# Own tokens' products between the k-steps of the first weight tiles, in a hybrid RWKV-7 / attention layer on eight cores

## The chip, the cores and the metric

The program runs on the 8 cores of one Trainium2 chip, the same code on each, with no exchange between them. The metric is the device time of the slowest core in microseconds (us). Each core answers for 64 of the 512 tokens ("own tokens"), and sees them at the end of a window of 512 tokens that is padded with zeros in front.

## The reference

One layer of a hybrid decoder, in float32, with SEQ 512 and D_MODEL 2048. Cut to what is computed:

```python
u = rmsnorm(h, norm_mix)
z = u @ w_in                                  # r k v | xw xa xg | fq fk fv ff
z_rw = z_rw + (z_prev - z_rw) * mu_shift      # token shift
y_rw = rwkv7_mixer(z_rw, ...)                 # 16 heads of 64, a recurrence over the tokens
y_fox = fox_mixer(fq, fk, fv, ff + b_f, ...)  # 16 heads of 64, attention with forget gates
h = h + concat([y_rw, y_fox]) @ w_out
h = h + square(relu(rmsnorm(h, norm_mlp) @ w_ff1)) @ w_ff2
gate = sigmoid(rmsnorm(h, norm_ple) @ w_ple_gate)
h = h + gate * (p @ w_ple_proj)
return rmsnorm(h, norm_final)
```

Keys and values are needed of all 512 tokens of the window; r, fq and the gate inputs xg only of the own tokens.

## The kernel before

**Two kinds of projection.** The columns of w_in that only own tokens need (r, xg, fq: 2208 columns) make w_first, 16 chunks of 128 rows and 1104 KB each. For each chunk, `first products` multiply the 64 own tokens' activations (x_near, which also holds the token before each) with it: 8 matmuls, of which the profile shows two records each, into banks 0 to 3 over all 16 chunks (lines 562 to 573). The other columns make 34 weight tiles (w_tiles) of 2048 rows by 128 columns: xwa, ff, then k, v, fk and fv of eight head pairs. A weight tile has 16 k-steps of 128 rows. It is loaded in two halves of 8 k-steps ("units", 512 KB) into a ring of three (w_raw). ScalarE makes the high part of a half (w_hi, line 965), POOL the low part (w_lo, line 1519), and TensorE multiplies three times in each k-step: high by high, high by low, low by high (lines 840 to 842), 128 by 512 each.

**The k-step as a clock.** After the three matmuls of k-step n (0 to 543) TensorE calls `side(n)`, which issues the side work that a table puts at n. ScalarE and VectorE run through the same n. `pre(n)` holds work done once. `features(i, n)` makes the inputs of the recurrence of head pair i from k-step 48 on (FEATURES), 25 steps long. `algebra(i, n)` does the chunked recurrence of pair i, for pair 0 from k-step 79 on. `fox(i, n)` is the attention of pair i, from k-step 113 on. Each engine works its list strictly in order, so an instruction waiting at its head holds all those behind it.

**The start in the kernel before.** SyncE issues every transfer, in one order and on one queue: par, x_near, then the 16 chunks of w_first into a ring of six (f_raw), with the 8 pairs of activation tiles (x_raw) behind chunks 1 to 8 and the constants behind chunk 11, then the half tiles (lines 486 to 515). TensorE does the first products of all 16 chunks, then one matmul that spreads the sum of squares over the partitions (line 576), and then begins the k-steps (it waits for all 16 activation tiles). ScalarE squares each activation tile and makes its high part (lines 959, 960); VectorE makes the low part and adds the squares (1163, 1169). Then VectorE and ScalarE make the normalizer rstd (1174, 973, 1176), which every eviction of a weight tile needs (1421). The token rows of the first products are copied to tok, transposed by TensorE at k-step 4 (596 to 600), scaled and mixed by VectorE (1179 to 1203), squared by ScalarE at 2, summed by TensorE at 14 (604), and made into queries by VectorE at 12 (1212 to 1219). The products that add the forget gate at the query stand at 60.

**The other waits in the order.** SyncE waits for token_sums_done before it loads valid (32 KB). POOL waits for it before its memsets of zk, zv, zwa and ec. The load of chunk k, from 6 on, waits until the products of chunk k - 6 are done. The load of half n waits for the low part of half n - 3.

**After the tiles.** The chunks of w_out, w_ff1, w_ff2 and w_gate (1 MB each) come into a ring of 21 slots (c_raw) that covers the activations and tiles once these are spent. Their matmuls are at line 930.

The ring in the kernel before is loaded with these lines:

```python
for k in range(KT):
    if k >= F_RAW:
        sp.wait_ge(sg("first_done"), k - F_RAW + 1)
    sp.dma_start(f_raw[k % F_RAW][:, :], w_first[k]).then_inc(sg(f"first_landed{k % F_RAW}"), 16)
    if k in WINDOW_AT:
        m = WINDOW_AT.index(k)
        sp.dma_start(x_raw[:, 2 * m:2 * m + 2, :], xT[:, 2 * m:2 * m + 2, :]).then_inc(sg(f"x_landed{m}"), 16)
```

## Time and profile before

| | us |
|---|---|
| median of 3 runs | 1174.22 (1173.04 to 1188.61) |
| the profiled execution | 1172.81 |
| its span on the slowest core (core 3) | 1171.0 |
| spans of the eight cores | 1161.8 to 1171.0 |
| TensorE (matmuls) busy | 971.9 |
| VectorE, ScalarE, POOL busy | 416.4, 279.4, 171.0 |

The profile is of core 3. Its page cuts the span into 40 slices of 29.3 us. The span is from the first to the last instruction; 1.8 us of the execution's time lie around it. Times in the rows below are microseconds from the start of the span. In a row of the timeline the first number is the start, the second the duration, then the engine and the line; brackets give the idle time of the engine ahead of it and what ended it. PE is TensorE, DVE VectorE, ACT ScalarE, SP SyncE. Matmul durations are from issue to end and overlap, so the pace is read from the starts.

### The profile page before, as it was taken

To read this page: it belongs to the slowest core of one execution; us is meant where nothing else is said; L and a number is where in the kernel's file an instruction comes from. 1 tells how busy PE (TensorE), PEld (TensorE's weight loads), DVE (VectorE), ACT (ScalarE), POOL (GpSimd) and SP (SyncE) were. 2 spreads that over 40 slices of the span, in tenths; PEclk is the share of its full clock that TensorE was granted. 3 is DMA by queue.
4 is the path that set the end of the run, shared out by engine and by line. 5 is a ranking of instruction groups with operands and counts; after the bars stand their busy time and mean duration, and the time that the engine had idled before them with its cause. 6 is when DMAs were issued, how large, how long until landed. Compare 5 with 4: busy or idle time off the path is not lost.

```text
span 1171.0 us, 23272 instructions; the slowest of 8 cores (1161.8 to 1171.0 us)
## 1 busy us (share of the span) xinstructions
PE 971.9 (83%) x10420; PEld 571.5 (49%) x10420; DVE 416.4 (36%) x806; ACT 279.4 (24%) x462; POOL 171.0 (15%) x81
## 2 busy tenths in 40 slices
PE   4679999899999999999999999866666766666664
PEld 1227777677777777777777753311111211111221
DVE  2407756658465758576783431000000000000001
ACT  2404525343434333443524221000000000000001
POOL 0004432123232223222232210000000000000000
PEclk9889999899999999999999899999999999999998
DMA  8992221112122221121115499999999999999994
GB/s 250 326 325 98 79 85 38 55 57 74 56 92 69 98 92 61 52 71 57 57 57 178 169 308 323 340 324 343 340 329 343 337 338 335 337 336 340 336 337 163
DMA packets 41346, 234.30 MB, mean 200 GB/s; under 512 B 6384, under 2 KB 6640, under 8 KB 18336
## 3 DMA queue, kind: packets, MB, share of 16 engines
q1 hardware_dynamic: 41248, 232.82, 59.9%
q8 instruction: 83, 1.36, 0.5%
q14 instruction: 15, 0.12, 0.0%
HBM read 232.28 MB, written 0.52 MB: 199 GB/s over the span
## 4 chain that ended last, share of the span: by engine, by line
PE 49%; DMA 41%; DVE 5%; ACT 2%; issue 1%; SPq 1%; POOL 0%; DVEq 0%; ACTq 0%
DMA c_raw<-w_ff 29%; PE bank L840 11%; PE bank L580 10%; PE bank L842 9%; PE bank L841 9%; DMA c_raw<-w_gate 6%; PE bank L930 4%; DMA f_raw<-w_first 4%; DMA w_raw<-w_tiles 2%; DVE rn L1259 1%; DVE rf L1382 1%; PE bank L626 1%; PE bank L795 1%; PE bank L777 1%; PE bank L776 1%
## 5 line engine op out<-in xcount | busy, mean ns | idle before, releaser
L1519 POOL TENSOR_TENSOR w_lo<-w_raw,w_hi 128x1024 fp32r<-128x1024 f32 x68 | 165.3, 2432 | 503.5 <-ACT w_hi L965 503.5
L840 PE MATMUL bank<-x_all,w_hi 128*128 128x512 f32 x544 | 234.8, 432 | 1.4 <-POOL w_lo L1519 1.2
L930 PE MATMUL bank<-c_raw,act_op 128*64 128x512 f32 x640 | 155.3, 613 | 72.5 <-DMA c_raw<-w_ff 57.0
L842 PE MATMUL bank<-x_all,w_lo 128*128 128x512 f32 x544 | 214.3, 394 | 0.0
L841 PE MATMUL bank<-x_all,w_hi 128*128 128x512 f32 x544 | 213.9, 393 | 0.0
L930 PE MATMUL bank<-c_raw,hid 128*64 128x512 f32 x512 | 125.5, 608 | 72.5 <-DMA c_raw<-w_ff 72.3
L1463 DVE TENSOR_TENSOR h<-bank,h 128x512 f32<-128x512 f32 x4 | 2.8, 691 | 392.5 <-PE bank L930 392.3
L930 PEld LDWEIGHTS bank<-c_raw,act_op 128*64 128x64 f32 x640 | 44.0, 138 | 179.5 <-DMA c_raw<-w_ff 89.9
L840 PEld LDWEIGHTS bank<-x_all,w_hi 128*128 128x128 f32 x544 | 102.7, 189 | 40.7 <-issue 15.8
L930 PEld LDWEIGHTS bank<-c_raw,hid 128*64 128x64 f32 x512 | 36.9, 137 | 160.5 <-issue 159.8
L842 PEld LDWEIGHTS bank<-x_all,w_lo 128*128 128x128 f32 x544 | 102.9, 189 | 23.0
L841 PEld LDWEIGHTS bank<-x_all,w_hi 128*128 128x128 f32 x544 | 103.3, 190 | 20.5 <-issue 3.8
L965 ACT ACTIVATE w_hi<-w_raw 128x1024 fp32r<-128x1024 f32 x68 | 71.8, 1057 | 110.7 <-PE bank L842 83.3
L569 PE MATMUL bank<-f_raw,x_near 128*64 128x512 f32 (+1 forms) x192 | 43.4, 595 | 32.5 <-DMA f_raw<-w_first 32.4
L1114 ACT ACTIVATE relu<-h 128x512 f32<-128x512 f32 x6 | 3.8, 630 | 204.2 <-DVE h L1463 202.5
L569 PEld LDWEIGHTS bank<-f_raw,x_near 128*64 128x64 f32 x192 | 15.0, 160 | 68.9 <-issue 40.6
L1367 DVE SCALAR_TENSOR_TENSOR st<-bank,ec,ecu 128x64 f32<-128x64 f32 x48 | 13.4, 279 | 81.7 <-PE bank L580 81.2
L1130 ACT ACTIVATE relu<-bank,ss 128x512 f32<-128x512 f32 x8 | 5.5, 687 | 136.3 <-PE bank L930 136.1
L580 PE MATMUL bank<-pm,nt 64*64 64x64 f32 x1024 | 33.8, 223 | 0.0
L1259 DVE RECIPROCAL rn<-rn 128x128 f32<-128x128 f32 x32 | 27.7, 914 | 8.2 <-ACT rn L1024 8.0
L580 PEld LDWEIGHTS bank<-pm,nt 64*64 64x64 f32 x1024 | 28.0, 133 | 3.9 <-issue 3.9
L580 PE MATMUL bank<-x,x 64*64 64x64 f32 x1088 | 29.5, 225 | 0.3 <-DVE v_own L1295 0.2
(261 smaller groups left out, 1179.0 us busy)
## 6 DMA issues: line engine op xcount, KB each, us to landing
c_raw<-w_ff SPq DMA_DIRECT2D x128, 1024.0 KB, 33.6
w_raw<-w_tiles SPq DMA_DIRECT2D x68, 512.0 KB, 3.9
f_raw<-w_first SPq DMA_DIRECT2D x16, 1104.0 KB, 24.2
c_raw<-w_out SPq DMA_DIRECT2D x16, 1024.0 KB, 10.1
c_raw<-w_gate SPq DMA_DIRECT2D x16, 1024.0 KB, 34.0
x_raw<-xT SPq DMA_DIRECT2D x8, 512.0 KB, 22.0
c_raw<-w_ple SPq DMA_DIRECT2D x2, 1024.0 KB, 11.7
cst<-consts SPq DMA_DIRECT2D x1, 1256.0 KB, 29.2
```

Source lines behind the costliest of these rows:

```text
L569: mm(bank[n][ph, 0:width], a, f[:, c0:c0 + width], start=k == 0, stop=k == KT - 1, skip_group_check=True)
L580: return mm(b[o, at:at + C], lhs(i), rhs(i), start=True, stop=True, skip_group_check=True)
L626: mm(s[4][:, :], lora_w[0:64, i * P:(i + 1) * P], tx[0:64, :], start=True, stop=True).then_inc(sg("decay_done"), 1)
L776: mm(s[4][:, :], qbd[:, i, :], kh[:, :], start=True, stop=False)
L840: mm(acc[g % 2][:, :], wh, x_all[:, kt, 0, :], start=kt == 0, stop=False)
L841: mm(acc[g % 2][:, :], wh, x_all[:, kt, 1, :], start=False, stop=False)
L842: last = mm(acc[g % 2][:, :], wl, x_all[:, kt, 0, :], start=False, stop=kt == KT - 1)
L930: last = mm(bank[pair + j][ph, :], a, c_raw[q % RING][:, f], start=q in starts, stop=q in ends, skip_group_check=True)
L965: A(w_hi[:, u % 2, :, :], w_raw[:, u % 3, :, :], ACT.Copy).then_inc(sg("w_hi_ready"), 1)
L1259: V.reciprocal(rn[:, f], rn[:, f]).then_inc(sg("k_inverse"), 1)
L1367: V.scalar_tensor_tensor(st[:, :], s[5][:, 0:C], ec[:, i % 2, c:c + 1], ecu[:, c, :], ALU.mult, ALU.add).then_inc(sg("state_stepped"), 1)
L1519: G.tensor_tensor(w_lo[:, n % 2, :, :], w_raw[:, n % 3, :, :], w_hi[:, n % 2, :, :].bitcast(F32), ALU.subtract).then_inc(sg("w_split"), 1)
```

## The change

The k-steps begin as soon as the first activation tiles and the first half tile are ready. The first products of chunk 0, 1, 2 are done in `pre(n)` after k-steps 1, 5 and 9, those of chunks 3 to 15 after k-steps 11, 14, 17, 20, 22, 25, 28, 31, 33, 36, 39, 42 and 45. SyncE's order becomes: x pair 0, half 0, chunk 0, x 1, x 2, chunk 1, x 3, half 1, x 4, chunk 2, x 5, 6, 7, chunk 3, half 2, chunk 4, half 3, a wait for rstd_ready, valid, then chunks 5 to 15 with half 4 and the constants behind 7, half 5 and the side weights behind 10, half 6 behind 12, half 7 behind 15. The spread of the squares moves to k-step 15 and bank 5, with a tile of ones that POOL fills. The transposes of the token rows move from k-step 4 to 49, the scaling on VectorE to 50, the mixing to 54, the gate sigmoids to 56, the query sums from 14 to 66, the query roots to 68, and the forget gate at the query from 60 to 75. Some tiles get other places in SBUF: two buffers of f_raw and tok lie in slots of the c_raw ring.

```diff
-BANK4 = sorted([(14, 0, 0, "q")] + [(f, i, 0, "decay") for i, f in enumerate(FEATURES)] + [(f + 8, i, 0, "k_sum") for i, f in enumerate(FEATURES)]
+BANK4 = sorted([(66, 0, 0, "q")] + [(f, i, 0, "decay") for i, f in enumerate(FEATURES)] + [(f + 8, i, 0, "k_sum") for i, f in enumerate(FEATURES)]
...
-BANK5 = sorted([(60, 0, 0, "cq")] + [(f, i, 0, "rate") for i, f in enumerate(FEATURES)]
+BANK5 = sorted([(75, 0, 0, "cq")] + [(f, i, 0, "rate") for i, f in enumerate(FEATURES)]
...
-    return read_of(uses[n - 1][3], uses[n - 1][1]) if n else ("first_banks_taken", 4)
+    return read_of(uses[n - 1][3], uses[n - 1][1]) if n else ("mean_square_ready", 1)
...
+FIRST_AT = [1, 5, 9] + [9 + 36 * (_k - 2) // 13 for _k in range(3, KT)]
+AHEAD = 3
+FIRST_END = FIRST_AT[-1] + 1
+TOKEN_SUMS, Q_SQUARES, FORGET_AT_QUERY = FIRST_END + 3, 66, 75
+UNIT_BEHIND = {3: 2, 4: 3, 7: 4, 10: 5, 12: 6, 15: 7}
...
+    at = [spare_at]
+    f_raw = [sb(f"f_raw{n}", [P, C0], at) for n in range(2)]
     tok = sb("tok", [P, DR + GATE + DR // 2], at)
     TOK_X, TOK_Q = DR, DR + GATE
+    assert at[0] <= spare_at + SPARE * D * 4
+    at = [work]
+    f_raw += [sb(f"f_raw{n}", [P, C0], at) for n in range(2, F_RAW)]
+    first_end = at[0]
...
+    at = [alg]
+    sqx = sb("sqx", [P, 2, T], at)
+    sumsq = sb("sumsq", [P, T], at)
+    first_ones = sb("first_ones", [P, P], at)
...
+    x_near = sb("x_near", [P, KT, OWN + 1], at)
...
+            def unit(n):
+
                 if n - 2 > 0:
...
-                if n == 2:
+
+            def first_rows(k):
+
+                if k >= F_RAW:
+                    sp.wait_ge(sg("first_done"), k - F_RAW + 1)
+                sp.dma_start(f_raw[k % F_RAW][:, :], w_first[k]).then_inc(sg(f"first_landed{k % F_RAW}"), 16)
+
+            for m in range(KT // 2):
+                sp.dma_start(x_raw[:, 2 * m:2 * m + 2, :], xT[:, 2 * m:2 * m + 2, :]).then_inc(sg(f"x_landed{m}"), 16)
+                if m in (0, 3):
+                    unit(m // 3)
+                if m in (0, 2, 4):
+                    first_rows(m // 2)
+            for k in range(AHEAD, KT):
+                first_rows(k)
+                if k in UNIT_BEHIND:
+                    unit(UNIT_BEHIND[k])
+                if k == 4:
+                    sp.wait_ge(sg("rstd_ready"), 1)
+                    sp.dma_start(valid[:, :], valid_in).then_inc(sg("valid_landed"), 16)
+                if k == 7:
+                    sp.dma_start(cst[:, :], consts).then_inc(sg("const_landed"), 16)
+                if k == 10:
                     for dst, src in ((amask[:, :], amask_in), (lora_w[:, :], wa_in)):
                         sp.dma_start(dst, src).then_inc(sg("side_landed"), 16)
-                    sp.wait_ge(sg("token_sums_done"), 1)
-                    sp.dma_start(valid[:, :], valid_in).then_inc(sg("valid_landed"), 16)
+
+            def chunk(q):
+
+                if q >= RING:
+                    sp.wait_ge(sg("c_done"), q - RING + 1)
+                sp.dma_start(c_raw[q % RING][:, :], chunks[q][3]).then_inc(sg(landed(q)[0]), 16)
...
+            for n in range(8, 2 * NT):
+                unit(n)
...
-            for k in range(KT):
+            def first(k):
+
...
-            pe.wait_ge(sg("const_landed"), 16)
-            pe.wait_ge(sg("squares_summed"), KT)
-            mm(bank[7][:, :], ones, sumsq[:, :], start=True, stop=True).then_inc(sg("sumsq_spread"), 1)
...
-                if n == 4:
-
+                if n in FIRST_AT:
+                    first(FIRST_AT.index(n))
+                if n == HOOKS - 1:
+                    pe.wait_ge(sg("squares_summed"), KT)
+                    pe.wait_ge(sg("cleared"), 1)
+                    mm(bank[5][:, :], first_ones[:, :], sumsq[:, :], start=True, stop=True).then_inc(sg("sumsq_spread"), 1)
+                if n == TOKEN_SUMS:
+
+                    pe.wait_ge(sg("const_landed"), 16)
...
-                if n == 14:
+                if n == Q_SQUARES:
                     pe.wait_ge(sg("q_squares"), 1)
+                    wait_bank(4, "q", 0)
                     mm(s[4][:, :], blk, qsq[:, :, :].rearrange("p i t -> p (i t)"), start=True, stop=True).then_inc(sg("q_sums_done"), 1)
-                if n == 60:
+                if n == FORGET_AT_QUERY:
...
-            pe.wait_ge(sg("x_lo"), KT)
...
-                if (g, a) == (1, 0):
-                    pe.wait_ge(sg("mean_square_ready"), 1)
                 for k in range(UK):
                     kt = a * UK + k
+                    if g == 0:
+                        pe.wait_ge(sg("x_lo"), kt + 1)
                     wh, wl = w_hi[:, u % 2, k, :], w_lo[:, u % 2, k, :]
...
             for j in range(KT):
                 act.wait_ge(sg(f"x_landed{j // 2}"), 16)
...
-            weights_hi(0)
-            weights_hi(1)
-            act.wait_ge(sg("first_done"), KT)
-            for dst, src in ((tok[:, 0:BANK], bank[0][:, :]), (tok[:, TOK_X:TOK_X + GATE], bank[2][:, 0:GATE])):
-                A(dst, src, ACT.Copy).then_inc(sg("token_rows_taken"), 1)
-            act.wait_ge(sg("mean_square_ready"), 1)
-            A(rstd[:, :], rstd[:, :], ACT.Sqrt).then_inc(sg("rms_ready"), 1)
+                if j in (3, 7):
+                    weights_hi(j // 4)
...
-                if n == 2:
+                if n == HOOKS - 1:
+                    act.wait_ge(sg("mean_square_ready"), 1)
+                    A(rstd[:, :], rstd[:, :], ACT.Sqrt).then_inc(sg("rms_ready"), 1)
+                if n == FIRST_END:
+                    act.wait_ge(sg("first_done"), KT)
+                    for dst, src in ((tok[:, 0:BANK], bank[0][:, :]), (tok[:, TOK_X:TOK_X + GATE], bank[2][:, 0:GATE])):
+                        A(dst, src, ACT.Copy).then_inc(sg("token_rows_taken"), 1)
+                if n == TOKEN_SUMS + 7:
                     act.wait_ge(sg("q_features"), 1)
...
-                if n == 10:
+                if n == Q_SQUARES + 1:
...
+                    act.wait_ge(sg("const_landed"), 16)
                     A(f2[:, :], f2[:, :], ACT.Ln, bias=cst[0:2 * NPAIR, C_ONE:C_ONE + 1]).then_inc(sg("f_log"), 1)
-                if n == 62:
+                if n == FORGET_AT_QUERY + 1:
...
-            dve.wait_ge(sg("first_done"), KT)
-            for dst, src in ((tok[:, BANK:DR], bank[1][:, :]), (tok[:, TOK_Q:TOK_Q + BANK], bank[3][:, :])):
-                V.tensor_copy(dst, src).then_inc(sg("token_rows_taken"), 1)
             dve.wait_ge(sg("sumsq_spread"), 1)
-            V.tensor_scalar(rstd[:, :], bank[7][:, :], 1.0 / D, EPS, ALU.mult, ALU.add).then_inc(sg("mean_square_ready"), 1)
+            V.tensor_scalar(rstd[:, :], bank[5][:, :], 1.0 / D, EPS, ALU.mult, ALU.add).then_inc(sg("mean_square_ready"), 1)
             dve.wait_ge(sg("rms_ready"), 1)
             V.reciprocal(rstd[:, :], rstd[:, :]).then_inc(sg("rstd_ready"), 1)
+            dve.wait_ge(sg("rstd_ready"), 1)
...
             def pre(n):
-                if n == 12:
+                if n == FIRST_END:
+                    dve.wait_ge(sg("first_done"), KT)
+                    for dst, src in ((tok[:, BANK:DR], bank[1][:, :]), (tok[:, TOK_Q:TOK_Q + BANK], bank[3][:, :])):
+                        V.tensor_copy(dst, src).then_inc(sg("token_rows_taken"), 1)
+                if n == TOKEN_SUMS + 1:
+                    dve.wait_ge(sg("rstd_ready"), 1)
+                    dve.wait_ge(sg("token_sums_done"), 1)
+                    for m in range(2):
+                        four = slice(4 * m, 4 * m + 4)
+                        pairs = bank[m][:, :].rearrange("p (i a t) -> p i a t", i=4, a=2)
+                        scaled(r_own[:, four, :], pairs[:, :, 0, :], own, n=4)
...
+                    last.then_inc(sg("q_features"), 1)
+                if n == TOKEN_SUMS + 5:
+                    for parts, m in ((slice(0, P), 0), (slice(0, 32), 2)):
...
+                    dve.sem_inc(sg("first_banks_taken"), 2)
+
+                    for parts, m, mu in ((slice(0, P), 0, "mu_g"), (slice(0, 32), 2, "mu_h")):
...
+                    dve.sem_inc(sg("gate_mixed"), 1)
+                    then(V.tensor_tensor(q_mix[:, :, :], q_mix[:, :, :], r_own[:, :, :], ALU.subtract))
+                    then(V.tensor_tensor(q_mix[:, :, :], q_mix[:, :, :], per_pair("mu_r"), ALU.mult))
+                    then(V.tensor_tensor(r_own[:, :, :], r_own[:, :, :], q_mix[:, :, :], ALU.add))
+                if n == Q_SQUARES:
                     dve.wait_ge(sg("q_sums_done"), 1)
                     V.tensor_scalar(qr[:, :, :], m8(s[4][:, :]), EPS, None, ALU.add).then_inc(sg("q_means"), 1)
-                if n == 12:
+                if n == Q_SQUARES + 2:
                     dve.wait_ge(sg("q_roots"), 1)
                     then(V.reciprocal(qr[:, :, :], qr[:, :, :]))
                     then(V.tensor_tensor(qf[:, :, :], qf[:, :, :], qr[:, :, :], ALU.mult))
-                    dve.wait_ge(sg("cleared"), 4)
                     for ph in heads:
                         last = V.tensor_scalar(qbd[ph, :, ph], qf[ph, :, :], qscale[ph, :], None, ALU.mult)
                     last.then_inc(sg("qbd_ready"), 1)
...
+                    if i == 0:
+                        dve.wait_ge(sg("cleared"), 6)
+                        dve.wait_ge(sg("const_landed"), 16)
...
+            G.memset(first_ones[:, :], 1.0).then_inc(sg("cleared"), 1)
             G.memset(qbd[:, :, :], 0.0).then_inc(sg("cleared"), 1)
+            G.memset(zwa[:, 0:1], 0.0).then_inc(sg("cleared"), 1)
...
-                if n == 1:
-                    pool.wait_ge(sg("sumsq_spread"), 1)
...
-                if n == 1:
-
-                    pool.wait_ge(sg("token_sums_done"), 1)
-                    for t in (zk, zv, zwa):
+                if n == 6:
+
+                    pool.wait_ge(sg("first_done"), KT)
+                    for t in (zk, zv):
                         G.memset(t[:, 0:1], 0.0).then_inc(sg("cleared"), 1)
                     G.memset(ec[:, :, NC - 1:NC], 1.0).then_inc(sg("cleared"), 1)
```

## Rows read from the trace of the kernel before

**Rows 1.** The page's 40 slices of 29.3 us: TensorE's busy tenths, DMA's.

```profile
PE   4679999899999999999999999866666766666664
...
DMA  8992221112122221121115499999999999999994
```

**Rows 2.** Windows: stretch, five engines' busy time, clock, DMA share, GB/s.

```profile
17.30:85.20 67.90, 49.63 (x230) 17.20 (x228) 20.76 (x32) 20.27 (x33) 0.00 (x0) 0.87 1.00 328
91.32:126.75 35.43, 35.43 (x161) 28.85 (x161) 29.88 (x36) 17.04 (x20) 14.94 (x10) 1.00 0.29 93
126.75:152.97 26.22, 25.98 (x172) 19.51 (x170) 18.80 (x23) 11.71 (x17) 10.13 (x4) 1.00 0.29 92
```

**Rows 3.** Waits of TensorE over the span: total, times, longest.

```profile
PE bank L930 <- DMA c_raw<-w_ff: 129.3, 110, 4.0
```

**Rows 4.** Timeline, TensorE: starts of k-steps 0, 5, 48, 80, and transposes.

```profile
91.32 0.47 PE L840 MATMUL bank<-x_all,w_hi 128*128 128x512 f32 x1 [0.79 <-POOL w_lo L1519]
...
94.81 1.03 PE L596 MATMUL bank<-cst,tok 128*128 128x128 f32 x8
...
96.26 0.48 PE L840 MATMUL bank<-x_all,w_hi 128*128 128x512 f32 x1
...
126.75 0.39 PE L840 MATMUL bank<-x_all,w_hi 128*128 128x512 f32 x1
...
152.97 0.50 PE L840 MATMUL bank<-x_all,w_hi 128*128 128x512 f32 x1
```

**Rows 5.** Timeline, TensorE: products of a chunk, late then early.

```profile
80.40 2.21 PE L569 MATMUL bank<-f_raw,x_near 128*64 128x512 f32 x12 [0.95 <-DMA f_raw<-w_first]
...
83.30 2.16 PE L569 MATMUL bank<-f_raw,x_near 128*64 128x512 f32 x12
...
23.74 3.91 PE L569 MATMUL bank<-f_raw,x_near 128*64 128x512 f32 x12 [2.25 <-DMA f_raw<-w_first]
```

**Rows 6.** Timeline of the first 23 us, VectorE, TensorE and ScalarE.

```profile
10.72 1.24 DVE L1158 TENSOR_TENSOR x_near<-x_near,par 128x1040 f32<-128x1040 f32 x1 [10.72 <-DMA x_near<-xT]
...
14.13 3.66 PE L569 MATMUL bank<-f_raw,x_near 128*64 128x512 f32 x12 [14.13 <-DMA f_raw<-w_first]
...
21.53 0.63 ACT L959 ACTIVATE sqx<-x_raw 128x512 f32<-128x512 f32 x1
...
22.67 0.61 ACT L959 ACTIVATE sqx<-x_raw 128x512 f32<-128x512 f32 x1
```

**Rows 7.** The tile w_raw from 90 to 160 us: duration ns min/median/max.

```profile
L1519 POOL TENSOR_TENSOR w_lo<-w_raw,w_hi x12: 2367/2400/2753, 88.8 to 154.6; 128x1024 fp32r<-128x1024 f32 x12
...
L965 ACT ACTIVATE w_hi<-w_raw x10: 1040/1060/1063, 101.0 to 153.4; 128x1024 fp32r<-128x1024 f32 x10
...
DMA to landing us min/median/max: 3.2/3.9/4.6
```

**Rows 8.** Timeline: the spread of the squares and the reciprocal.

```profile
89.40 1.13 PE L576 MATMUL bank<-sumsq,cst 128*128 128x512 f32 x2
...
92.62 3.35 DVE L1176 RECIPROCAL rstd<-rstd 128x512 f32<-128x512 f32 x1 [1.22 <-ACT rstd L973]
```

**Rows 9.** Timeline, VectorE in the first features, then TensorE's first algebra.

```profile
135.54 0.69 DVE L1254 TENSOR_SCALAR rn<-bank 128x512 f32<-128x512 f32 x1 [4.19 <-PE bank L632]
...
142.03 2.98 DVE L1264 SCALAR_TENSOR_TENSOR ex<-ks,par,rn 128x512 f32<-128x512 f32 x1 [0.25 <-DVE zv L1421]
...
151.87 1.16 PE L580 MATMUL bank<-x,x 64*64 64x64 f32 x64 [0.23 <-DVE v_own L1295]
```

**Rows 10.** Window of the moved VectorE work, columns as in rows 2.

```profile
96.61:111.88 15.27, 15.27 (x66) 11.97 (x65) 13.53 (x23) 7.33 (x10) 5.17 (x7) 1.00 0.36 120
```

**Rows 11.** Timeline, VectorE and POOL at r_own.

```profile
101.85 0.69 DVE L1202 TENSOR_TENSOR q_mix<-q_mix,par 128x512 f32<-128x512 f32 x1
...
102.16 2.61 POOL L1519 TENSOR_TENSOR w_lo<-w_raw,w_hi 128x1024 fp32r<-128x1024 f32 x1 [5.39 <-ACT w_hi L965]
...
102.57 2.75 DVE L1203 TENSOR_TENSOR r_own<-r_own,q_mix 128x512 f32<-128x512 f32 x1
```

More of the change, by code:

```diff
@@ L282, in build @@
     F_RAW = 6
-    at = [work]
-    f_raw = [sb(f"f_raw{n}", [P, C0], at) for n in range(F_RAW)]
-    sqx = sb("sqx", [P, 2, T], at)
-    sumsq = sb("sumsq", [P, T], at)
-    x_near = sb("x_near", [P, KT, OWN + 1], at)
-    assert at[0] <= nc.sbuf_usable_end
-    at = [work]
+    at = [spare_at]
+    f_raw = [sb(f"f_raw{n}", [P, C0], at) for n in range(2)]
     tok = sb("tok", [P, DR + GATE + DR // 2], at)
     TOK_X, TOK_Q = DR, DR + GATE
+    assert at[0] <= spare_at + SPARE * D * 4
+    at = [work]
+    f_raw += [sb(f"f_raw{n}", [P, C0], at) for n in range(2, F_RAW)]
+    first_end = at[0]
     at = [work]
@@ L436, in build @@
     before_own = slice(T - OWN - 1, T - 1)
-    WINDOW_AT = list(range(1, KT // 2 + 1))
     blocks = [8 * g + 4 * j + b for j in range(2) for g in range(2) for b in range(4)]
@@ L562, in _ @@
             pe.wait_ge(sg("near_gained"), 1)
-            for k in range(KT):
+            def first(k):
                 pe.wait_ge(sg(f"first_landed{k % F_RAW}"), 16 * (k // F_RAW + 1))
@@ L1175, in _ @@
             dve.wait_ge(sg("rms_ready"), 1)
             V.reciprocal(rstd[:, :], rstd[:, :]).then_inc(sg("rstd_ready"), 1)
+            dve.wait_ge(sg("rstd_ready"), 1)
             def scaled(dst, src, tokens, parts=slice(0, P), n=NPAIR):
                 return V.tensor_tensor(dst, src, rstd[parts, None, tokens].broadcast_to([parts.stop, n, OWN]), ALU.mult)
-            dve.wait_ge(sg("rstd_ready"), 1)
-            dve.wait_ge(sg("token_sums_done"), 1)
-            for n in range(2):
-                four = slice(4 * n, 4 * n + 4)
-                pairs = bank[n][:, :].rearrange("p (i a t) -> p i a t", i=4, a=2)
-                scaled(r_own[:, four, :], pairs[:, :, 0, :], own, n=4)
-                scaled(q_mix[:, four, :], pairs[:, :, 1, :], before_own, n=4).then_inc(sg("first_banks_taken"), 1)
@@ L1188, in _ @@
-            q_pairs = bank[2][:, :].rearrange("p (b a t) -> p b a t", b=4, a=2)
-            for a in range(2):
-                last = scaled(qf[:, 4 * a:4 * a + 4, :], q_pairs[:, :, a, :], own, n=4)
-            last.then_inc(sg("q_features"), 1)
-            for parts, n in ((slice(0, P), 0), (slice(0, 32), 2)):
-                scaled(xg_mix[parts, n:n + 1, :], bank[3][parts, n * OWN:(n + 1) * OWN].rearrange("p (a t) -> p a t", a=1), own, parts, 1)
-                then(scaled(xg_mix[parts, n + 1:n + 2, :], bank[3][parts, (n + 1) * OWN:(n + 2) * OWN].rearrange("p (a t) -> p a t", a=1), before_own, parts, 1))
@@ L1195, in _ @@
-            dve.sem_inc(sg("first_banks_taken"), 2)
-            for parts, n, mu in ((slice(0, P), 0, "mu_g"), (slice(0, 32), 2, "mu_h")):
-                then(V.tensor_tensor(xg_mix[parts, n + 1, :], xg_mix[parts, n + 1, :], xg_mix[parts, n, :], ALU.subtract))
-                then(V.scalar_tensor_tensor(xg_mix[parts, n, :], xg_mix[parts, n + 1, :], pc(mu)[parts, :], xg_mix[parts, n, :], ALU.mult, ALU.add))
-            dve.sem_inc(sg("gate_mixed"), 1)
-            then(V.tensor_tensor(q_mix[:, :, :], q_mix[:, :, :], r_own[:, :, :], ALU.subtract))
@@ L1202, in _ @@
-            then(V.tensor_tensor(q_mix[:, :, :], q_mix[:, :, :], per_pair("mu_r"), ALU.mult))
-            then(V.tensor_tensor(r_own[:, :, :], r_own[:, :, :], q_mix[:, :, :], ALU.add))
             def shift(dst, d, src, mu):
@@ L1209, in pre @@
             def pre(n):
-                if n == 12:
+                if n == FIRST_END:
[9 more added lines that the diff above has]
+                        scaled(r_own[:, four, :], pairs[:, :, 0, :], own, n=4)
+                        scaled(q_mix[:, four, :], pairs[:, :, 1, :], before_own, n=4).then_inc(sg("first_banks_taken"), 1)
+                    q_pairs = bank[2][:, :].rearrange("p (b a t) -> p b a t", b=4, a=2)
+                    for a in range(2):
+                        last = scaled(qf[:, 4 * a:4 * a + 4, :], q_pairs[:, :, a, :], own, n=4)
+                    last.then_inc(sg("q_features"), 1)
```

36 lines of the change are left out of this document (17 added, 19 removed).

## The prediction

> **What bounds the kernel now.** I read the page's slices first [rows 1], then the windows, the waits of TensorE and SyncE, and the timeline of the first 153 us. Three stretches show. Up to slice 3 the DMA engines are full and TensorE is not: between 17.3 and 85.2 us they are busy the whole time at 328 GB/s, while TensorE is busy for 49.6 of 67.9 us [rows 2]. From 91.3 us on it is the reverse: TensorE is busy all of 35.4 us and DMA moves 93 GB/s [rows 2]; that lasts to slice 22, about 650 us, and from slice 23 on DMA is full again [rows 1]. In the last stretch TensorE waits 129.3 us for w_ff [rows 3], and those transfers cannot start before the weight tiles give up their buffers. So a microsecond gained or lost before the tiles end moves the whole tail with it, and the place to measure is one k-step late enough that old and new order agree again. I take k-step 80 (the first of the sixth weight tile): from there on both kernels issue the same work. In the run before, k-step 0 starts at 91.32, k-step 48 at 126.75 and k-step 80 at 152.97 us [rows 4].
>
> The change moves 46 us of first products, hidden today behind DMA, into the stretch where TensorE is full, and in return the tiles start early, with 18 MB of w_first loaded beside them. I work out when k-step 80 starts.
>
> **Units.** A k-step takes 0.68 us: 35.43 us for 48 of them [rows 4], less 1.5 for transposes and 1.0 for the query sums (below), is 0.686, and the steps beside such side work are a tenth longer than the rest. The products of one chunk take 2.90 us at full clock: 80.40 to 83.30 [rows 5]. Sixteen are 46.4 us. x_near has landed at 10.7 us and the first chunk, 1.13 MB, at 14.1 us [rows 6]: 3.4 us for 1.13 MB, which agrees with the 328 GB/s of the window. I use 0.323 MB per us: 3.5 us a chunk, 1.6 us for a pair of activation tiles or half a weight tile (0.52 MB each).
>
> **Stage A, up to the spread of the squares.** The new order after x_near is x0, half tile 0, chunk 0, x1, x2, chunk 1, x3, half 1, x4, chunk 2, x5, x6, x7, chunk 3, half 2, chunk 4, half 3. From 10.6 us, x1 lands at 19.0. ScalarE needs 2.3 us for its two tiles (a tile's square at 21.53, the next one's at 22.67 [rows 6]), then 1.06 us for the weights' high part, and POOL 2.4 us for the low part [rows 7]: TensorE's first k-step is at 24.8 us, 66.5 us earlier than now. Then 16 k-steps, 5 chunks and the spread are 10.9 + 14.5 + 0.9 = 26.3 us. The last of what they need, chunk 4, lands at 10.6 + 11.4 MB / 0.323 = 45.9 us, when TensorE is just getting to it, so landings cost next to nothing. TensorE begins at half clock: after a pause of 2.25 us twelve products took 3.91 us where they take 2.21 after a pause of 0.95 [rows 5]; I add 1.7 us. The spread ends at 52.8 us.
>
> **Stage B, a stall that the diff brings in.** After chunk 4 and half tile 3 SyncE waits for rstd_ready before it issues the small transfer of valid, and chunk 5 stands behind it on the same queue. The eleven chunks from 5 on, half tiles 4 to 7, the constants and the side weights stand behind it too. The normalizer now comes out of the spread at the end of k-step 15: 89.40 + 1.13 to 92.62 + 3.35 is 5.45 us [rows 8], so SyncE goes on at 58.3 us. A half tile takes 3.9 us from issue to landing [rows 7], of which 1.6 is its own transfer, so 2.3 us stand before any first byte; chunk 5 takes 2.3 + 3.5 = 5.8 us and lands at 64.1 us. TensorE has done k-steps 16 and 17 by 54.2 us and wants chunk 5 then: it waits 9.9 us, and restarts at half clock, 1.7 us more. DMA is idle for about as long, so its lead over TensorE is gone too. Bounds: below, nothing is lost if chunk 5 is somehow in time; above, 12 us with the clock.
>
> **Stage C, to k-step 48.** Eleven chunks and 30 k-steps are 31.9 + 20.4 = 52.3 us, plus 1.7 for the clock. Landings: after chunk 5 come 6, 7, half 4, the constants, 8: chunk 8 is there at 80.2 us, TensorE wants it at 79.9. Chunk 11 is there at 94.8, wanted at 94.3. From there on TensorE is the slower side (9 k-steps and 3 chunks take 14.8 us, the transfers 3 times 3.5 and a half tile). So 0.8 us of waits: k-step 48 starts at 64.1 + 52.3 + 1.7 + 0.8 = 118.9 us, 7.9 us before today. The buffers do not bind: the load of chunk k waits for the products of chunk k - 6, long done by then.
>
> **Stage D, k-steps 48 to 79.** Today this takes 26.2 us. The transposes of the token rows move in from k-step 4 (1.5 us: 94.81 to 96.26 [rows 4]) and the query sums from k-step 14 (two products, about 1.0 us as the spread's are): 28.7 us. The larger part is VectorE. Today it does the first feature pair from the start of k-step 48 to 151.8 us, and it is already late: TensorE waits 0.23 us for v_own at 151.87 before the first algebra step [rows 9]. The change puts in front of it, at k-steps 50, 54, 66 and 68, the scaling of the token rows, the mixing of gates and r_own, and the query roots. Today they are all of VectorE's work between 96.61 and 111.88 us, 13.5 us busy of 15.3 [rows 10]. There they lie beside early k-steps, and nobody waits for them. VectorE has idle time to take some of it: 4.19 us before k_floor at 135.54 [rows 9]. It also gets a new wait, about 1.9 us, for the transposes of k-step 49. So features are ready 13.5 - 4.2 + 1.9 = 11.2 us later against k-step 48 than now, TensorE is there 2.5 us later, and 8.7 us of stall would come out. ScalarE stands in it too: its gate sigmoids at k-step 56 wait for VectorE, and the exponentials and the weights' high part for half tile 8 are queued behind, so part of the stall is taken earlier, at k-step 64 (low part not ready) and at k-step 75 (queries not ready). The bounds are 4 us, if the instructions that last 2.75 us [rows 11] and 2.98 us [rows 9] today take the 0.7 us of their neighbours, and 14 us, if the exponentials and square root trail by their whole queue and the clock drops again. I take 8, near the direct sum. K-step 80 starts at 118.9 + 28.7 + 8 = 155.6 us, against 152.97.
>
> About r_own's 2.75 us: the instruction of the same shape before it takes 0.69, and it began at 102.57 while POOL was splitting from 102.16 to 104.77 [rows 11]. The Trainium skill (SBUF — State Buffer, section "Who interferes with whom") says that VectorE and GpSimd hold a shared port pair for a whole instruction and the other blocks fully. By that, each of the moved SBUF-only instructions that meets a split ends behind it; the trace agrees (2.75 against 0.69 us).
>
> **Sum.** k-step 80 is 2.6 us later; nothing behind it changes. On the profiled execution's own 1172.8 us (span 1171.0 and 1.8 around it) that is 1175.4 us. The median of the runs shown is 1174.2, so this is no change: 2%, or 23 us, is about what a measurement of this kernel can tell from none.
>
> **The rivals.**
> 1. The slower one: VectorE's and ScalarE's backlog costs its upper bound. For it: VectorE is late today by 0.23 us with no slack, and three of the moved instructions of 0.69 us could each be held 2.1 us by a split, 6.3 us. Against: 7.4 us of VectorE's 26.2 are idle [rows 2]. Price: 14 instead of 8, and 3.4 us of half clock after two stalls over 2 us: 1184.8 us. The kernel is slower than before from 5.4 us of stall in stage D on (8 - 2.6); from 11 us on it is this rival.
> 2. Chunk 5 is not late, or only by a little. For it: the half tiles loaded after rstd_ready are small and early, so only this one chunk is exposed. Against: the queue order is fixed and rstd needs all 16 squares and the spread behind k-step 15. Price: 9.9 + 1.7 less, 1163.8 us.
> 3. VectorE's backlog is covered and only stage B is paid: 8 less 1, 1168.4 us. For it: VectorE idles 7.4 us of today's 26.2, and only 4.2 were counted as cover. Against: the rest of that idle time is waits for ScalarE's roots, which come later too.
> 4. Both are covered, the change as it would be without its waits: 1175.4 - 11.6 - 8 = 1155.8 us. Faster by over 2% needs less than 1151, below even this: it would need the DMA to run faster than 0.323 MB per us in stage C as well.
>
> The Trainium skill (TensorE: Matmul & The Clock Gate, section "What's actually happening") says of the clock that "the default state is throttled, and activity releases the throttle"; by that every new stall also costs products at 1.2 GHz. The trace agrees (3.91 against 2.21 us), and without it the sum would be 1172.0.
>
> **How the numbers follow.** Forecast 0.47, rival 1 0.18, rival 2 0.10, rival 3 0.15, rival 4 0.10. The range reaches to rival 1 and a little over, and between rivals 2 and 4: 1160 to 1186 us. All cases lie within 2% of now; for what no row shows I leave 0.04 to faster and 0.03 to slower.
>
> **What would show it.** First weight tile product near 25 us; a wait of TensorE of 8 to 12 us for w_first near 54 us, with a gap in DMA of the same length; k-step 48 near 119 us; VectorE busy without a gap from k-step 50 to 79, with TensorE waiting for a low part, the queries and v_own some 8 us in all; the rest the same, 2 to 3 us later. If there is no w_first wait near 54 us, stage B is wrong; if the time of k-steps 48 to 79 is below 32 us, stage D is.

## The result, and the profile after

The changed kernel takes 1186.97 us in the median of 20 runs, the kernel before 1174.53 us in 20 runs beside them. The ratio is 1.0102, with a 95% interval of 1.0079 to 1.0125: about 1% slower, where the forecast was 1175.4 us and a range to 1186. It is within the 2% called no change, but the loss is real, and the interval excludes the forecast. The profiled execution took 1182.62 us (span 1180.6, core 1), the one of before 1172.81. In some executions the cores of one die, or of both, show a lower granted clock and the time is longer, mostly by 1 to 5%, so beside the ratios I also give an undisturbed time, the median of the executions in which every core's clock is 0.965 or more.

The page's slices, TensorE, its clock and DMA, of after [rows 1]:

```profile
PE   1979999899999999999999999966666766666664
PEclk9989999799999999999999899999999999999998
DMA  8599121111113331121114789999999999999994
```

From slice 5 on the pictures are nearly alike. At the start DMA falls to 5 tenths in slice 2, where it was full, and is full in slice 4 instead; TensorE is full one slice after its first products and has a dent in slice 3. The windows of core 1 (stretch, length, five engines' busy time, clock, DMA share, GB/s) put sizes to them [rows 2]:

```profile
31.25:48.68 17.43, 17.43 (x87) 8.69 (x83) 11.18 (x16) 11.64 (x18) 4.11 (x2) 1.00 0.85 296
53.95:72.11 18.16, 8.43 (x30) 3.72 (x28) 6.18 (x5) 1.58 (x2) 2.34 (x1) 0.72 0.57 177
72.11:124.88 52.77, 52.77 (x253) 26.66 (x251) 8.99 (x11) 9.70 (x12) 7.24 (x6) 1.00 0.86 275
124.88:161.61 36.73, 31.63 (x187) 23.57 (x186) 27.02 (x45) 13.97 (x22) 9.50 (x4) 0.91 0.18 58
```

TensorE is full from 31 to 49 us and from 72 to 125 us. In the second window it is idle for 9.7 of 18.2 us and DMA runs at 177 GB/s; in the fourth, from k-step 48 to k-step 80, it is idle for 5.1 us. The waits of TensorE name two of the causes (us in total, times, longest; rows 3 are from the same view of before); a third, which is no wait, comes with experiment 3:

```profile
PE bank L959 <- DMA c_raw<-w_ff: 128.0, 107, 2.9
PE bank L869 <- POOL w_lo L1554: 28.1, 3, 25.2
...
PE bank L593 <- DMA f_raw<-w_first: 9.7, 1, 9.7
...
PE bank L641 <- DVE qbd L1253: 2.7, 1, 2.7
```

The wait for w_ff is what it was, 128.0 for 129.3 us [rows 3]: the tail has moved as a whole. In TensorE's timeline of core 1 (start, length) the first two k-steps, chunk 0, k-step 2, the spread, chunk 5 and k-steps 18, 48, 64 and 80 are these, to be read against rows 4 and 5:

```profile
25.20 0.77 PE L869 MATMUL bank<-x_all,w_hi 128*128 128x512 f32 x1 [25.20 <-POOL w_lo L1554]
...
26.62 0.63 PE L869 MATMUL bank<-x_all,w_hi 128*128 128x512 f32 x1
...
28.03 3.39 PE L593 MATMUL bank<-f_raw,x_near 128*64 128x512 f32 x12
31.25 1.02 PE L596 MATMUL bank<-f_raw,x_near 128*64 128x512 f32 x4
32.21 0.50 PE L869 MATMUL bank<-x_all,w_hi 128*128 128x512 f32 x1
...
54.52 0.40 PE L871 MATMUL bank<-x_all,w_lo 128*128 128x512 f32 x1
54.75 1.02 PE L619 MATMUL bank<-sumsq,first_ones 128*128 128x512 f32 x2
...
66.89 4.22 PE L593 MATMUL bank<-f_raw,x_near 128*64 128x512 f32 x12 [9.73 <-DMA f_raw<-w_first]
70.89 1.28 PE L596 MATMUL bank<-f_raw,x_near 128*64 128x512 f32 x4
72.11 0.50 PE L869 MATMUL bank<-x_all,w_hi 128*128 128x512 f32 x1
...
124.88 0.39 PE L869 MATMUL bank<-x_all,w_hi 128*128 128x512 f32 x1
...
142.11 0.50 PE L869 MATMUL bank<-x_all,w_hi 128*128 128x512 f32 x1 [2.45 <-POOL w_lo L1554]
...
155.76 0.28 PE L641 MATMUL bank<-cst,c 16*64 16x8 f32 x4 [2.66 <-DVE qbd L1253]
...
161.61 0.50 PE L869 MATMUL bank<-x_all,w_hi 128*128 128x512 f32 x1
```

And SyncE's timeline shows who held chunk 5 back: nothing is issued for 29 us, until the wait for rstd_ready ends and valid goes out. VectorE's reciprocal, which makes rstd, ends at 60.55.

```profile
30.75 0.57 SPq L503 DMA_DIRECT2D w_raw<-w_tiles  x1
60.58 0.34 SPq L523 DMA_DIRECT2D valid<-valid_in  x1
60.97 1.36 SPq L509 DMA_DIRECT2D f_raw<-w_first  x3
```

```profile
57.20 3.35 DVE L1205 RECIPROCAL rstd<-rstd 128x512 f32<-128x512 f32 x1 [0.70 <-ACT rstd L1002]
```

One core is a poor ruler for a few us, so from here on I use means over the 8 cores of the start of a k-step, each read from that core's TensorE timeline (us):

| kernel | 0 | 16 | 18 | 48 | 64 | 80 | 128 |
|---|---|---|---|---|---|---|---|
| before | 90.0 | 103.6 | 105.1 | 125.6 | 139.4 | 151.8 | 203.5 |
| after | 25.2 | 55.3 | 72.5 | 126.0 | 143.2 | 162.5 | 214.2 |
| forecast of after | 24.8 | 52.8 | 68.7 | 118.9 | | 155.6 | |
| e1_valid_behind_11 | 25.0 | 54.6 | 59.4 | 112.2 | 129.4 | 148.0 | 199.7 |
| e3_chunks_by_three | 25.0 | 51.2 | 53.0 | 109.1 | 126.3 | 145.1 | 196.8 |
| e5_two_of_eight | 25.2 | 50.4 | 54.0 | 100.3 | 117.5 | 136.4 | 188.1 |
| e6_first_half_early | 18.3 | 51.2 | 56.1 | 109.6 | 126.8 | 145.6 | 197.4 |
| e7_all | 18.0 | 48.4 | 50.1 | 106.9 | 124.1 | 137.4 | 190.5 |
| e8_changed_again | 25.0 | 54.6 | 71.9 | 126.1 | 143.4 | 162.7 | |

The changed kernel stands there twice, in two profiles (after and e8_changed_again), and their means differ by up to 0.7 us; smaller differences between rows mean nothing. K-step 80 is 10.7 us later than before, and 80 to 128 takes 51.7 us in both. The last product of the last weight tile starts 10.5 us later (697.5 for 687.0), and the mean span of a core is 9.4 us longer (1177.5 for 1168.1). So the loss is all made by k-step 80 and carried to the end, as the prediction took it to be; only it is four times the 2.6 us.

### The profile page after: what moved, and what is told of

Read it like the earlier page. It is cut to its first block, busy times and chain, and to the rows that moved or that the text cites. A ratio compares the mean times of both kernels' runs of the same rounds, so it can differ in the third digit from the quotient of the medians.

```text
span 1180.6 us, 23269 instructions; the slowest of 8 cores (1169.9 to 1180.6 us)
## 1 busy us (share of the span) xinstructions
PE 976.0 (83%) x10420; PEld 573.5 (49%) x10420; DVE 410.3 (35%) x806; ACT 277.0 (23%) x460; POOL 170.1 (14%) x82
## 4 chain that ended last, share of the span: by engine, by line
PE 53%; DMA 36%; DVE 6%; ACT 2%; issue 1%; SPq 1%; POOL 0%; DVEq 0%; ACTq 0%
DMA c_raw<-w_ff 29%; PE bank L869 11%; PE bank L602 10%; PE bank L871 9%; PE bank L870 9%; DMA c_raw<-w_gate 5%; PE bank L959 4%; PE bank L593 3%; PE bank L596 1%; DVE rn L1296 1%; DMA x_raw<-xT 1%; DVE rf L1417 1%; PE bank L656 1%; PE bank L807 1%; PE bank L825 1%
## 5 line engine op out<-in xcount | busy, mean ns | idle before, releaser
L869 PE MATMUL bank<-x_all,w_hi 128*128 128x512 f32 x544 | 239.1, 440 | 28.2 <-POOL w_lo L1554 28.1
L871 PE MATMUL bank<-x_all,w_lo 128*128 128x512 f32 x544 | 216.7, 398 | 0.0
L870 PE MATMUL bank<-x_all,w_hi 128*128 128x512 f32 x544 | 216.3, 398 | 0.0
L959 PE MATMUL bank<-c_raw,act_op 128*64 128x512 f32 x640 | 153.8, 607 | 72.0 <-DMA c_raw<-w_ff 56.1
L871 PEld LDWEIGHTS bank<-x_all,w_lo 128*128 128x128 f32 x544 | 104.3, 192 | 23.7
L593 PE MATMUL bank<-f_raw,x_near 128*64 128x512 f32 (+1 forms) x192 | 38.5, 539 | 9.7 <-DMA f_raw<-w_first 9.7
L1402 DVE SCALAR_TENSOR_TENSOR st<-bank,ec,ecu 128x64 f32<-128x64 f32 x48 | 13.4, 279 | 83.1 <-PE bank L602 82.7
L1296 DVE RECIPROCAL rn<-rn 128x128 f32<-128x128 f32 x32 | 27.7, 914 | 10.3 <-ACT rn L1056 10.2
L593 PEld LDWEIGHTS bank<-f_raw,x_near 128*64 128x64 f32 x192 | 13.1, 145 | 36.3 <-issue 26.1
```

Source lines behind the costliest of these rows:

```text
L593: mm(bank[n][ph, 0:width], a, f[:, c0:c0 + width], start=k == 0, stop=k == KT - 1, skip_group_check=True)
L869: mm(acc[g % 2][:, :], wh, x_all[:, kt, 0, :], start=kt == 0, stop=False)
L870: mm(acc[g % 2][:, :], wh, x_all[:, kt, 1, :], start=False, stop=False)
L871: last = mm(acc[g % 2][:, :], wl, x_all[:, kt, 0, :], start=False, stop=kt == KT - 1)
L959: last = mm(bank[pair + j][ph, :], a, c_raw[q % RING][:, f], start=q in starts, stop=q in ends, skip_group_check=True)
L1296: V.reciprocal(rn[:, f], rn[:, f]).then_inc(sg("k_inverse"), 1)
```

## The experiments

Theory before them: two waits that the change brings in cost some 12 us (valid ahead of chunk 5) and 8 us (VectorE's and ScalarE's backlog in k-steps 48 to 79), and some 5 us more go to TensorE's 16 changes between k-steps and chunk products. Rival: w_first's bandwidth sets stage C, so a stall taken away comes back as waits for later chunks. The kernels were timed on two chips, each beside the kernel before.

**1. valid behind chunk 11.** SyncE's wait is put where rstd is long there.

```
-                if k == 4:
+                if k == 11:
                     sp.wait_ge(sg("rstd_ready"), 1)
                     sp.dma_start(valid[:, :], valid_in)...
```

> The changed kernel with one edit: the wait for rstd_ready and the load of valid stand behind chunk 11 instead of chunk 4. Theory (the queue stands for rstd_ready and chunk 5 behind it costs TensorE 9.0 to 11.6 us on the eight cores, and 2 us of half clock): no wait for w_first of over 1.5 us near k-step 17, k-step 80 some 12 us earlier on each core, time 11 to 13 us under the changed kernel, a ratio to the kernel before of 0.999 to 1.001. Rival (the transfers are the bound of the whole start, the wait only moved them): waits for w_first appear between k-steps 20 and 45 and give back 6 us or more, ratio 1.005 or above.

K-step 18 starts at 59.4 instead of 72.5 us and k-step 80 at 148.0 instead of 162.5. Of these 14.5 us, 13.1 are there by k-step 18: the wait (9.0 to 11.6 us over the cores of after, mean 10.3) and chunk 5's products at the low clock (5.0 us to the next k-step in the mean, instead of 3.0). The waits of TensorE up to 170 us, core 2, no longer have w_first in them:

```profile
PE bank L869 <- POOL w_lo L1554: 26.9, 2, 24.5
PE bank L641 <- DVE qbd L1253: 2.7, 1, 2.7
```

Nothing came back: from k-step 18 to 48 it takes 52.8 us, against 53.5. The time is 0.9946 of before (0.9900 to 0.9991), lower than the 0.999 to 1.001 expected, against 1.0102 for the change; the undisturbed time is 1.9 us below before's. One line in a queue's order is thus more than the whole loss; the rival that later chunks would take its place fails.

**2. Query work later.** The query sums go to k-step 84 and the forget gate at the query to 98, with the query tiles in a free place.

```
-TOKEN_SUMS, Q_SQUARES, FORGET_AT_QUERY = FIRST_END + 3, 66, 75
+TOKEN_SUMS, Q_SQUARES, FORGET_AT_QUERY = FIRST_END + 3, 84, 98
...
-    at = [alg + 5 * 2048]
+    at = [spare_at]
...
```

> The changed kernel with the query sums at k-step 84, the query roots at 86 and the forget gate at the query at 98 (and their tiles in buffers that the chunks have left), so that some 6 us of VectorE no longer stand before the first features. Theory (VectorE's backlog sets k-steps 64 to 79): the wait for qbd (2.7 us) is gone, features of pair 0 are ready some 5 us earlier, k-steps 48 to 79 take 30 to 32 us instead of 36.7, time 4 to 6 us lower, ratio 1.005 to 1.007. Rival (ScalarE's queue, not VectorE, sets it): the wait for the low part at k-step 64 grows or stays, k-steps 48 to 79 take 34 us or more, time lower by 2 us at most.

Its time can't be told: six runs lie between 1177.0 and 1242.2 us. Core 3 in the profile shows where the work went. K-steps 48 to 79 took 30.0 us there (30.0 to 31.0 on cores 4 to 7) instead of 36.6, and the wait for qbd is gone; but k-steps 80 to 127 took 55.4 instead of 51.7, with a new wait for qm:

```profile
PE bank L595 <- DMA f_raw<-w_first: 10.8, 3, 9.2
PE bank L604 <- DVE qm L1358: 2.2, 1, 2.2
PE bank L604 <- DVE v_own L1334: 0.5, 1, 0.5
```

So of 6.6 us, 3.7 are given back (1.0 of it the query sums themselves, 2.2 the new wait), and 2.9 are gained. The wait for a low part near k-step 64, 2.4 us, stayed, so it is not the queries' doing.

**3. Chunks in threes.** On kernel 1; chunks 3 to 15 come one after k-step 11 and three after each of 20, 28, 36 and 45, so TensorE changes its kind of product 8 times less often.

```
-FIRST_AT = [1, 5, 9] + [9 + 36 * (_k - 2) // 13 for _k in range(3, KT)]
+FIRST_AT = [1, 5, 9, 11] + [_n for _n in (20, 28, 36, 45) for _ in range(3)]
...
```

> The kernel of the first of these runs (valid behind chunk 11), and the products of chunks 4 to 15 done three chunks at a time, after k-steps 20, 28, 36 and 45, so that TensorE changes 8 times between products and k-steps instead of 16 times. Theory (each change costs about 0.3 us, which makes 5 us of what the forecast missed): k-step 48 some 2.5 us earlier than with valid behind chunk 11 alone, ratio lower by 0.002. Rival (the extra is in the products themselves, whatever stands around them): no difference beyond 0.5 us. A wait for chunk 6 at k-step 20 may hide either, and will show in the trace.

K-step 48 starts at 109.1 instead of 112.2 us: 3.1 us for 8 switches, 0.39 each, and neither kernel waits for w_first on any core. What a switch is made of can be seen in TensorE's timeline. In the changed kernel (core 1), with one chunk between k-steps:

```profile
78.19 0.40 PE L869 MATMUL bank<-x_all,w_hi 128*128 128x512 f32 x1
78.43 0.39 PE L870 MATMUL bank<-x_all,w_hi 128*128 128x512 f32 x1
78.65 0.40 PE L871 MATMUL bank<-x_all,w_lo 128*128 128x512 f32 x1
78.98 2.21 PE L593 MATMUL bank<-f_raw,x_near 128*64 128x512 f32 x12
81.02 1.03 PE L596 MATMUL bank<-f_raw,x_near 128*64 128x512 f32 x4
81.98 0.50 PE L869 MATMUL bank<-x_all,w_hi 128*128 128x512 f32 x1
...
82.78 0.40 PE L869 MATMUL bank<-x_all,w_hi 128*128 128x512 f32 x1
```

In this one (core 2), with three in a row:

```profile
71.46 2.16 PE L593 MATMUL bank<-f_raw,x_near 128*64 128x512 f32 x12
...
74.31 2.16 PE L593 MATMUL bank<-f_raw,x_near 128*64 128x512 f32 x12
```

Start to start, a chunk takes 2.85 us behind another and 3.00 from 78.98 to the k-step at 81.98. The step into it, 78.65 to 78.98, is 0.33 us where steps between products of a k-step are 0.23; the k-step behind it takes 0.80 us instead of 0.69. Together 0.32 us with 2.90 for a chunk, or 0.37 with the 2.85 of one behind another, which is what this experiment compares; none of it is marked as a wait. The Trainium skill (TensorEngine Tiling (Array Packing), section "Key Properties") says that changing the tiling mode drains TensorE; the chunk products use 64 columns of the array and the k-steps 128. The trace agrees for the 0.10 us of the step into a chunk: the spread is f32 too but 128 columns wide, and the step into it is 0.23 (54.52 to 54.75). For the rest the runs do not tell the change of width from that of type: behind the 128-wide transposes at k-step 49 a k-step also takes 0.78 us. The time is 0.9899 of before (0.984 to 0.9958), the lowest ratio of the study, though its interval overlaps kernel 1's; the undisturbed time is 4.4 us below before's, 2.5 more than in experiment 1.

**4. No mixing and no query features.** It leaves out the mixing of gates and r_own and the query's reciprocal and product, so less is computed; all else is the changed kernel.

```
-                    then(V.tensor_tensor(r_own[:, :, :], r_own[:, :, :], q_mix[:, :, :], ALU.add))
...
-                    then(V.reciprocal(qr[:, :, :], qr[:, :, :]))
-                    then(V.tensor_tensor(qf[:, :, :], qf[:, :, :], qr[:, :, :], ALU.mult))
```

> The changed kernel without VectorE's mixing of the gates and of r_own with the token before, and without the reciprocal and product of the query norm (left out: some 7.5 us of VectorE's work between k-steps 54 and 68; the output then has no token shift in r and xg and no query norm). Theory (VectorE's backlog is the cost in k-steps 48 to 79): both waits there go (low part 2.4 us, queries 2.7 us) and what is held before v_own, k-steps 48 to 79 take 29 to 31 us, time 6 to 8 us lower, ratio about 1.004. Rival (something else makes these k-steps long, the switches between kinds of matmul or the clock): under 3 us lower.

K-steps 48 to 79 take 29.2 us (core 3, 125.83 to 155.01) instead of 36.6. Both waits are gone; of VectorE only a small one for v_own is left, as before [rows 9]:

```profile
PE bank L869 <- POOL w_lo L1548: 25.4, 1, 25.4
PE bank L593 <- DMA f_raw<-w_first: 11.0, 1, 11.0
PE bank L602 <- DVE v_own L1326: 0.6, 1, 0.6
```

So the moved VectorE work costs 7.4 us in this stretch (forecast 8), and what TensorE itself took over 3.0 with that v_own wait (forecast 2.5). The interval of the ratio, 1.0016 (0.9967 to 1.0064), holds the 1.004 that 7 us less than the change would be; the undisturbed time is 5.0 us less than the changed kernel's, a little under the 6 to 8 expected.

VectorE's timeline in the changed kernel shows the queue that was added up in stage D. The order is mixing, features, the query's reciprocal, and behind it the features' last steps:

```profile
136.28 0.69 DVE L1244 TENSOR_TENSOR r_own<-r_own,q_mix 128x512 f32<-128x512 f32 x1
...
142.07 3.39 DVE L1296 RECIPROCAL rn<-rn 128x128 f32<-128x128 f32 x4 [3.76 <-ACT rn L1056]
...
149.32 3.35 DVE L1250 RECIPROCAL qr<-qr 128x512 f32<-128x512 f32 x1
152.70 1.90 DVE L1251 TENSOR_TENSOR qf<-qf,qr 128x512 f32<-128x512 f32 x1
154.64 0.98 DVE L1253 TENSOR_SCALAR qbd<-qf,qscale 64x512 f32<-64x512 f32 x2
```

TensorE's wait for qbd ends at 155.76, right behind the last row. The other wait runs through ScalarE and POOL. ScalarE does the high part of half tile 8 behind exponentials that wait for VectorE; then POOL, which had idled 8.13 us, makes the low part until 142.06, and TensorE goes on at 142.11:

```profile
138.53 1.04 ACT L988 ACTIVATE w_hi<-w_raw 128x1024 fp32r<-128x1024 f32 x1
```

```profile
139.72 2.34 POOL L1554 TENSOR_TENSOR w_lo<-w_raw,w_hi 128x1024 fp32r<-128x1024 f32 x1 [8.13 <-PE bank L871]
```

r_own took 0.69 us this time, not 2.75 [rows 11]: no split was under way. The product for qf met one (POOL splits from 151.69 to 154.06) and took 1.90 us where others of its shape take 0.69. The Trainium skill (SBUF — State Buffer, section "Who interferes with whom") makes the port pair that VectorE and GpSimd share an exclusive lock; the trace agrees for this product, which reads two tiles of SBUF. The reciprocal ahead of it reads one, overlaps the same split by 1.0 us and takes its usual 3.35, so not every instruction that meets a split is held.

**5. Two of eight products.** On kernel 1; for chunks 1 to 15 the first six groups of products are left out, which leaves the landing of w_first as the limit.

```
+                        if k == 0:
+                            mm(bank[n][ph, 0:width], a, f[:, c0:c0 + width], start=True, stop=True, ...)
...
```

> The kernel with valid behind chunk 11, and only 2 of the 8 matmuls of each chunk from 1 to 15 (left out: the own tokens' r and gate inputs beyond chunk 0, so the output is that of other weights). It asks how far behind TensorE the transfers stand once the queue's wait is gone. TensorE has 15 x 2.0 = 31 us less to do up to k-step 45. Theory (TensorE is the bound of k-steps 18 to 45, the transfers are not far behind): k-step 48 comes earlier, but only until the 28 MB up to chunk 15 have landed at 0.323 MB per us, near 97 us: k-step 48 near 100 to 102 us instead of 112, with waits for w_first of 15 to 20 us in all. Rival (transfers have ample room): k-step 48 near 82 us, no waits for w_first.

K-step 48 starts at 100.3 us, 11.9 earlier than in kernel 1, and TensorE (core 3) now waits for w_first, for 9.4 to 16.0 us on the eight cores (mean 12.6, less than the 15 to 20 expected):

```profile
PE bank L597 <- DMA f_raw<-w_first: 16.0, 7, 6.9
```

That is about the floor that the loads set with this order of the queue. Of its time there is one run, which I do not use. The change at 126.0 and kernel 1 at 112.2 us are above it, so in stage C TensorE sets the time and not DMA.

**6. First weight conversion early.** On kernel 1; ScalarE makes the first half tile's high part behind activation tile 1 instead of 3.

```
-                if j in (3, 7):
+                if j in (1, 7):
                     weights_hi(j // 4)
```

> The kernel with valid behind chunk 11, and the high part of the first half tile made behind the second activation tile instead of the fourth. Theory (TensorE is the bound from its first k-step to k-step 48, so an earlier start is kept): first k-step at 19 to 21 us instead of 25, k-step 48 some 3 to 5 us earlier than 112, ratio to before 0.003 lower than with the valid edit alone. Rival (activation tiles and chunks 3 and 4 set k-steps 10 to 15 anyway): first k-step earlier, but k-step 16 and k-step 48 within 1 us of before.

The first k-step starts at 18.3 us, 6.7 earlier, but k-step 48 only 2.6 earlier than in kernel 1, less than the 3 to 5 expected, because TensorE now catches up with the loads: it waits for w_first for 1.8 to 3.4 us on each core, most of it between 38 and 49 us. Ratio 0.9966 (0.9909 to 1.0024): against kernel 1 this can't be told.

**7. All four.** Kernels 1, 3 and 6 together, with the queries late and their reciprocal cut in four pieces, at k-steps 86, 87, 90 and 91.

```
+                if n in Q_PIECES:
+                    m = 2 * Q_PIECES.index(n)
+                    then(V.reciprocal(qr[:, m:m + 2, :], qr[:, m:m + 2, :]))
```

> All edits together: valid behind chunk 11, chunks by three, the first half early, and the query sums at k-step 84, the query reciprocal in four pieces at 86, 87, 90 and 91 and the queries at 94, where VectorE idles today. If the costs add as the single runs say (13 to 14 us for the valid edit, 3 for the chunks by three, 3 to 5 for the start, and 3 net of what k-steps 80 to 103 gave back for the late queries, more if the pieces avoid that), k-step 128 comes 23 to 27 us before that of the changed kernel, and the ratio to the kernel before is 0.985 to 0.990. If they do not add (the transfers become the bound when TensorE is relieved), waits for w_first show and the ratio stays above 0.990.

K-step 128 starts at 190.5 us, 23.7 earlier than in the changed kernel and 13.0 earlier than before. The time is 0.9937 of before (0.9884 to 0.9990), so 1.2 to 13.5 us less. The k-steps came as expected (23 to 27 us), the ratio did not (0.985 to 0.990), and TensorE waits up to 2.7 us for w_first again. In its profile the last product of the last tile starts 13.4 us earlier in the mean (673.6 for 687.0) but on core 0 at 685.1, 11.5 us behind that mean, and core 0 is also the slowest at 1157.7 us, the mean span being 1149.3. The time is that of the slowest core, so part of the gain goes to the spread between cores. The undisturbed executions say the same: the mean span of a core is 11.2 us below before's (1150.4 for 1161.6), the slowest core's time only 6.9, and it stands 6.7 us above the mean where it stood 4.4. Why a core falls behind was not tried.

**8. The changed kernel again**, on the second chip.

> The changed kernel itself once more, on the chip of these runs, so that the others can be set against it. Every theory expects what was measured: a ratio to the kernel before of 1.008 to 1.0125, a wait of 9 to 11.6 us for chunk 5 on each core, k-steps 48 to 79 in 36 to 37 us.

Ratio 1.0115 (1.0059 to 1.0170), waits for chunk 5 of 9.0 to 11.4 us, k-steps 48 to 79 in 36.6 us: the same picture.

The undisturbed times, each against the kernel before on the same chip (us):

| kernel | executions | median | against before |
|---|---|---|---|
| e8_changed_again | 5 | 1179.4 | +12.4 |
| e4_no_mixing | 8 | 1174.4 | +7.4 |
| e1_valid_behind_11 | 8 | 1165.1 | -1.9 |
| e6_first_half_early | 7 | 1164.0 | -2.9 |
| e3_chunks_by_three | 6 | 1162.6 | -4.4 |
| e7_all | 6 | 1160.0 | -6.9 |

## Why the prediction was wrong

The waits that it named were there, close to their sizes; what failed is the price of a chunk between k-steps, 2.90 us, where a cost was missing altogether, and so the sum was too small. K-step 80 was put 2.6 us later than before, and the mean of the cores is 10.7 later. The 8.1 us between come from the table, one difference at a time:

- **Baseline, 1.2 us.** The forecast measured against core 3, the slowest (152.97 us); the mean of the cores is 151.8, and the changed kernel's own slowest core was another.
- **Stage A, 2.5 us.** K-step 16 at 55.3 instead of 52.8. The first k-step was 0.4 late (25.2 for 24.8). Five chunks were put in at 2.90 us each, and each costs 0.32 more: 1.6 us. The half clock was put at 1.7 us and cost 2.7: the two first k-steps took 2.83 us, 1.5 more than at full clock, and chunk 0's products 4.3 in the mean of the cores instead of 3.0. Against that, 0.4 of the spread's 0.9 us comes behind the start of k-step 16 and so in stage B.
- **Stage B, 1.3 us.** The stall, its cause and its place were right. It is 10.3 us for 9.9, and TensorE took chunk 5 up 5.92 us after its issue for 5.8. Its products took 5.0 us in the mean (5.2 on core 1), for 2.90 + 1.7, and k-steps 16 and 17, with the rest of the spread and the step into the chunk, 2.0 for 1.4. Experiment 1 shows the whole stall to be worth 12.4 us (k-steps 16 and 17 with chunk 5 took 17.2 us, and 4.9 without it), where I had 11.6.
- **Stage C, 3.3 us.** K-steps 18 to 48 took 53.5 us for 50.2. Here the sum was 10 chunks and 30 k-steps by durations from rows in which each kind of product runs by itself [rows 4, 5]; no row of before had one between the others, and I gave the joint no cost and no bounds. At 0.32 it is 3.2 us. The 0.8 us for landings was about right: 0.6 us in the mean, from none on four cores to 2.0 on core 0. Experiment 3 confirms it, with 3.1 us for 8 joints.
- **Stage D, -0.2 us.** 36.5 us for 36.7. The backlog is 7.4 us (experiment 4) for 8, in the two places that the prediction named: 2.45 us for a low part at k-step 64 and 2.66 for the queries at 75; the rest is clock (granted 0.70 from 142.1 to 144.5 us and 0.69 from 155.7 to 158.5). The third place, v_own, did not show; I take it that TensorE had been held up ahead of it long enough. VectorE was not busy without a gap: it idled 3.76 us for ScalarE's root.

So the step that failed is one term, a chunk at 2.90 us, sixteen times: its true size between k-steps is 3.22, and 16 times 0.32 is 5.1 of the 8.1 us. The range fell short with it, since it was made of the rivals about waits and had no bound for this cost, which speaks only against the change. Rival 1's 1184.8 us lies near the measurement, but for another reason: it was the backlog at 14 us, and that was 7.4. Rival 2 (chunk 5 not late) and rivals 3 and 4 (backlog covered) did not come about. Experiment 1 has rival 2's condition: it was priced at 11.6 us below the forecast, and k-step 80 comes 14.5 us before that of the changed kernel.

Where the expected gain went can be said as a ledger to k-step 80. The first k-step is 64.8 us earlier and the 80 k-steps take 75.5 us longer: 46.4 for the chunk products, 5.1 for the joints, 12.3 for chunk 5's wait and clock, 10.3 for stage D less 2.5 that only moved there, 2.7 for the start at half clock, 0.9 for the spread, 0.6 for landings in stage C. These make 75.8. Moving 46 us of hidden work into a stretch without spare time on TensorE could bring at most the 64.8 less 46.4 and 0.9, or 17.5 us, and joints, stall and backlog are more than that.

Experiments 1, 3 and 7 are each faster than before by about 1% or less; the intervals of their ratios overlap. The undisturbed times stand in the order that the k-steps give, 1.9, 4.4 and 6.9 us below before's.
